# Attention probabilities in two halves: one signal per half of a score row, and row sums added by TensorE before a single inversion

## What was changed

The exponentials of a step are always two ScalarE instructions of 512 columns, each with its own signal and its own partial row sum; the transposes of a half wait for the signal of that half alone. The partial sums of a pair are kept in a table of two halves (zeroed once, since a prompt tile has one half only). At the end of a pair two accumulating matmuls with the identity add and turn that table in place of the transpose of the inverses, and one VectorE reciprocal takes the place of ScalarE's copy out of PSUM. The VectorE reciprocal of every step is gone.

```diff
@@ -693,11 +693,6 @@
 
             return [u for u in range(UNITS) if last_step[u] + (4 if u in SPLIT else 3) == n and (u in (2, 3)) in soon]
 
-        def tile_of(n):
-
-            b, tiles = steps[n]
-            return slice(b % 3 * 4 + tiles[0], b % 3 * 4 + tiles[-1] + 1)
-
         def half_place(n, h):
 
             k, x = (0, h) if is_prompt(n) else (4 * h, steps[n][1][0] % 2)
@@ -714,7 +709,7 @@
         pT_hi = [m.sb(f"pT_hi{s}", [P, 8, 2 * P], F32R) for s in range(2)]
         pT_lo = [m.sb(f"pT_lo{s}", [P, 8, 2 * P], F32R) for s in range(2)]
         neg_max = m.sb("neg_max", [P, 2, 2])
-        row_sum, inv_sum, inv_row = m.sb("row_sum", [P, 4]), m.sb("inv_sum", [P, 2, N_TILES]), late.inv_row
+        row_sum, inv_row = m.sb("row_sum_by_half", [P, 2, 2, N_TILES]), late.inv_row
         inv_as_rows = (slice(0, 2 * N_TILES), slice(0, P))
         o_low = m.sb("o_low", [V_DIM, 2, 2 * P])
         o_out = late.o_out
@@ -749,10 +744,10 @@
         t_done, t_hi_done, t_lo_done = m.sem("b_t_done"), m.sem("b_t_hi_done"), m.sem("b_t_lo_done")
         o_done, inv_done, o_low_copied, o_added = (
             m.sem("b_" + x) for x in ("o_done", "inv_done", "o_low_copied", "o_added"))
-        inv_turned, inv_copied = m.sem("b_inv_turned"), m.sem("b_inv_copied")
+        sums_turned = m.sem("b_sums_turned")
         o_stored = [m.sem(f"b_o_stored{s}") for s in range(2)]
         inv_stored, o_late_stored = late.inv_stored, late.o_late_stored
-        window_step = m.sem("b_window_step")
+        window_step, sums_zeroed = m.sem("b_window_step"), m.sem("b_sums_zeroed")
 
 
 
@@ -821,7 +816,7 @@
                         sp.wait_ge(o_done, UNITS * i + 2 * b + 2)
                         load_v(sp.snap((2 * i + 2 + head) * 2 * V_DIM), head)
                     if b == BLOCKS - 1:
-                        sp.wait_ge(inv_copied, i + 1)
+                        sp.wait_ge(inv_done, i + 1)
                         heads = bass.ds(2 * i if last else sp.snap(2 * i), 2)
                         sp.dma_start(dram["inv"][heads, :].rearrange("h (t p) -> (h t) p", p=P), inv_row[:, :]).then_inc(inv_stored, 16)
                     sp.wait_ge(o_added, UNITS * i + 2 * b + 2)
@@ -838,6 +833,7 @@
         def _(pool):
 
             clear_numbers(pool, used_by_project)
+            pool.memset(row_sum[:, :, :, :], 0.0).then_inc(sums_zeroed, 1)
             pool.memset(u_in[:, :], 0.0).then_inc(window_step, 1)
             steps, loads = 1, 0
             pool.wait_ge(table_loaded[1], 16)
@@ -909,21 +905,19 @@
                 tiles = steps[n][1]
                 act.wait_ge(t_done, HALVES * i + 2 * max(n - 1, 0))
                 act.wait_ge(max_done, STEPS * i + n + 1)
-                width = 2 * BLK // len(tiles)
-                for x, t in enumerate(tiles):
-                    last = act.activation(probs[:, n % 2, x * width:(x + 1) * width], ps_s[n % 2][:, x * width:(x + 1) * width],
-                                          ACT.Exp, bias=neg_max[:, n % 2, x:x + 1], accum_out=row_sum[:, t:t + 1])
-                last.then_inc(exp_done, 1)
+                if n == 0:
+                    act.wait_ge(sums_turned, i)
+                for x in range(2):
+                    t, half = (tiles[x], 0) if is_prompt(n) else (tiles[0], x)
+                    column = steps[n][0] % 3 * 4 + t
+                    act.activation(probs[:, n % 2, x * BLK:(x + 1) * BLK], ps_s[n % 2][:, x * BLK:(x + 1) * BLK], ACT.Exp,
+                                   bias=neg_max[:, n % 2, x * (len(tiles) - 1):x * (len(tiles) - 1) + 1],
+                                   accum_out=row_sum[:, half, steps[n][0] // 3, column:column + 1]).then_inc(exp_done, 1)
 
             def copy_low(i, unit):
                 act.wait_ge(o_done, UNITS * i + unit + 1)
                 act.wait_ge(o_added, UNITS * i + max(unit - 1, 0))
                 act.activation(o_low[:, unit % 2, :], ps_unit[unit][V_DIM:P, :], ACT.Copy).then_inc(o_low_copied, 1)
-
-            def copy_inverses(i):
-                act.wait_ge(inv_turned, i + 1)
-                act.wait_ge(inv_stored, 16 * i)
-                act.activation(inv_row[:, :], ps_q[inv_as_rows], ACT.Copy).then_inc(inv_copied, 1)
 
             def round_keys(i, blocks=range(3)):
                 for blk in blocks:
@@ -956,12 +950,12 @@
                 copy_low(i, UNITS - 2)
                 if not last:
                     round_keys(i + 1, (2,))
-                copy_inverses(i)
                 copy_low(i, UNITS - 1)
 
             round_keys(0, (0,))
             round_q(0, 0)
             round_keys(0, (1, 2))
+            act.wait_ge(sums_zeroed, 1)
             with act.Fori(0, PAIRS - 1) as i:
                 step(i)
             step(PAIRS - 1, last=True)
@@ -1000,22 +994,23 @@
 
             def maximum(i, n):
                 count = len(steps[n][1])
-                dve.wait_ge(exp_done, STEPS * i + max(n - 1, 0))
+                dve.wait_ge(exp_done, 2 * STEPS * i + 2 * max(n - 1, 0))
                 dve.wait_ge(s_done, STEPS * i + n + 1)
                 nc.vector.tensor_reduce(neg_max[:, n % 2, 0:count], ps_s[n % 2][:, :].rearrange("p (x c) -> p x c", x=count),
                                         op=ALU.max, axis=AX.X, negate=True).then_inc(max_done, 1)
 
             def rest_probsT(i, n):
-                unit, tiles = unit_of[n], slice(steps[n][1][0], steps[n][1][-1] + 1)
-                dve.wait_ge(exp_done, STEPS * i + n + 1)
-                if n == 0:
-                    dve.wait_ge(inv_turned, i)
-                nc.vector.reciprocal(inv_sum[:, steps[n][0] // 3, tile_of(n)], row_sum[:, tiles]).then_inc(inv_done, 1)
+                unit = unit_of[n]
                 for h in range(2):
                     dve.wait_ge(t_hi_done, HALVES * i + 2 * n + h + 1)
                     at = half_place(n, h)
                     nc.vector.tensor_tensor(pT_lo[unit % 2][at], ps_t[h][:, :].rearrange("p (k t) -> p k t", t=P),
                                             f32(pT_hi[unit % 2][at]), ALU.subtract).then_inc(t_lo_done, 1)
+
+            def invert_sums(i):
+                dve.wait_ge(sums_turned, i + 1)
+                dve.wait_ge(inv_stored, 16 * i)
+                nc.vector.reciprocal(inv_row[:, :], ps_q[inv_as_rows]).then_inc(inv_done, 1)
 
             def divide(i, unit):
 
@@ -1072,6 +1067,7 @@
                     rest_q(i + 1, 0)
                     rest_keys(i + 1, (0, 1))
                 divide(i, UNITS - 2)
+                invert_sums(i)
                 if not last:
                     rest_keys(i + 1, (2,))
                 divide(i, UNITS - 1)
@@ -1098,7 +1094,7 @@
                 if b or not isinstance(i, int) or i:
                     pe.wait_ge(q_rotated, BLOCKS * i + b)
                 if b == 1:
-                    pe.wait_ge(inv_copied, i)
+                    pe.wait_ge(inv_done, i)
                 if head == 0:
                     pe.wait_ge(q_loaded[blk], 32)
                 for k in range(QT_):
@@ -1118,7 +1114,7 @@
                 elif n == first_step[2]:
                     pe.wait_ge(kr_rest_loaded, 64)
                 pe.wait_ge(q_lo_done, BLOCKS * i + b + 1)
-                pe.wait_ge(exp_done, STEPS * i + max(n - 1, 0))
+                pe.wait_ge(exp_done, 2 * STEPS * i + 2 * max(n - 1, 0))
                 for x in range(2):
                     t, key = (tiles[x], S_SAMPLE) if is_prompt(n) else (tiles[0], x * BLK)
                     rows, cols = slice(t * P, (t + 1) * P), slice(key, key + BLK)
@@ -1128,7 +1124,7 @@
 
             def transpose_probs(i, n):
                 for h in range(2):
-                    pe.wait_ge(exp_done, STEPS * i + n + 1)
+                    pe.wait_ge(exp_done, 2 * STEPS * i + 2 * n + h + 1)
                     pe.wait_ge(t_lo_done, HALVES * i + max(2 * n + h - 1, 0))
                     for k in range(4):
                         last = nc.tensor.transpose(ps_t[h][:, k * P:(k + 1) * P],
@@ -1175,10 +1171,13 @@
                     key_block(i + 1, 0)
                     key_block(i + 1, 1)
                 outputs(i, UNITS - 2)
-                pe.wait_ge(inv_done, STEPS * i + STEPS)
+                pe.wait_ge(exp_done, 2 * STEPS * i + 2 * STEPS)
                 pe.wait_ge(q_rotated, BLOCKS * i + (BLOCKS if last else BLOCKS + 1))
                 pe.wait_ge(o_added, UNITS * i + UNITS - 2)
-                nc.tensor.transpose(ps_q[inv_as_rows], inv_sum[:, :, :].rearrange("p h t -> p (h t)"), ident[:, :]).then_inc(inv_turned, 1)
+                for half in range(2):
+                    last_half = nc.tensor.matmul(ps_q[inv_as_rows], row_sum[:, half, :, :].rearrange("p h t -> p (h t)"), ident[:, :],
+                                                 start=half == 0, stop=half == 1)
+                last_half.then_inc(sums_turned, 1)
                 if not last:
                     key_block(i + 1, 2)
                 outputs(i, UNITS - 1)
```

## What the kernel has to compute

```python
def block(args):
    qn, qr = args
    sc = (jnp.einsum('bqhd,bkhd->bhqk', qn, k_nope, preferred_element_type=jnp.float32)
          + jnp.einsum('bqhd,bkd->bhqk', qr, k_rope, preferred_element_type=jnp.float32)) * scale
    p = jax.nn.softmax(sc, axis=-1)
    return jnp.einsum('bhqk,bkhd->bqhd', p.astype(v.dtype), v)
```

## Where the time went without the edit

| what | value |
| --- | --- |
| median of 3 executions | 1306.43 us (1303.58 to 1306.99) |
| the profiled execution | 1306.65 us, span 1304.8 us |
| transposes of the probabilities on TensorE | first at 236.2 us, last at 570.4 us |
| 300 to 550 us, each stretch of 50 us | TensorE busy 47.74 to 48.70, VectorE 39.17 to 40.61, ScalarE 32.76 to 34.40 |
| exponentials, `probs<-ps_scores`, 96 | 93.5 us busy on ScalarE |
| rounding `pT_hi`, 160 | 87.1 us busy on ScalarE |
| rests `pT_lo`, 160 | 101.5 us busy on VectorE |
| maxima `neg_max`, 80 | 97.7 us busy on VectorE |

### Profiler output for the unedited kernel

One profiled execution on the slowest core, in us unless ns is written; L12 is line 12 of the kernel. 1 busy time (PEld: TensorE's weight loads), 2 busy tenths in 40 slices (PEclk: granted clock), 3 DMA queues, 4 the chain that ended last, 5 costly groups with the idle time before them and its releaser, 6 DMA issues. The chain is left out here.

```text
span 1304.8 us, 21729 instructions
## 1 busy us (share of the span) xinstructions
PE 1169.1 (90%) x7322; PEld 1054.1 (81%) x7322; DVE 921.6 (71%) x1538; ACT 687.1 (53%) x1191; POOL 377.1 (29%) x437
## 2 busy tenths in 40 slices
PE   5999998789999999989999925999999999999960
PEld 4999997678888888877888715999999999999950
DVE  7655534587877788776566884777777777777738
ACT  4222223566666666662222233667766666776636
POOL 1322210256430000002222132333444343334317
PEclk9999999999999999989999956999999999999985
DMA  8244476832321013038555715888888888888738
GB/s 302 87 165 164 147 240 224 252 119 87 96 64 50 8 35 118 13 107 236 180 162 168 252 65 187 264 274 273 261 280 276 271 289 278 266 255 283 209 83 335
DMA packets 161363, 242.24 MB, mean 186 GB/s; under 512 B 13248, under 2 KB 123424, under 8 KB 161312
## 3 DMA queue, kind: packets, MB, share of 16 engines
q1 hardware_dynamic: 151456, 206.97, 47.4%
q0 software_dynamic: 9856, 34.61, 10.1%
HBM read 179.37 MB, written 62.18 MB: 185 GB/s over the span
## 5 line engine op out<-in xcount | busy, mean ns | idle before, releaser
L2263 PE MATMUL ps_gate_up<-xT_hi_lo,w_hi 128*128 128x384 f32 x896 | 262.9, 357 | 1.4 <-DVE xT_hi_lo L2192 1.4
L2264 PE MATMUL ps_gate_up<-xT_hi_lo,w_lo 128*128 128x192 f32 x896 | 225.2, 251 | 0.0
L2264 PEld LDWEIGHTS ps_gate_up<-xT_hi_lo,w_lo 128*128 128x128 f32 x896 | 171.6, 192 | 0.6
L2263 PEld LDWEIGHTS ps_gate_up<-xT_hi_lo,w_hi 128*128 128x128 f32 x896 | 169.6, 189 | 2.4 <-issue 1.7
L2187 DVE TENSOR_TENSOR w_lo<-w_raw,w_hi 128x2048 fp32r<-128x2048 f32 x63 | 143.8, 2282 | 0.0
L1005 DVE TENSOR_REDUCE neg_max<-ps_scores 128x1 f32<-128x1024 f32 (+1 forms) x80 | 97.7, 1221 | 49.2 <-PE ps_scores L76 48.5
L905 ACT ACTIVATE pT_hi<-ps_probsT 128x512 fp32r<-128x512 f32 x160 | 87.1, 596 | 72.6 <-PE ps_probsT L1134 72.2
L2127 ACT ACTIVATE w_hi<-w_raw 128x2048 fp32r<-128x2048 f32 x62 | 118.4, 1910 | 0.0
L2044 POOL TENSOR_TENSOR d_wait_carrier<-d_zero 128x1 f32<-128x1 f32 x78 | 37.3, 478 | 274.2 <-PE ps_xT L2253 144.7
L1017 DVE TENSOR_TENSOR pT_lo<-ps_probsT,pT_hi 128x512 fp32r<-128x512 f32 x160 | 101.5, 674 | 4.4 <-ACT pT_hi L905 4.3
L914 ACT ACTIVATE probs<-ps_scores,neg_max 128x1024 f32<-128x1024 f32 (+1 forms) x96 | 93.5, 979 | 20.6 <-DVE neg_max L1005 20.3
(11 more groups left out here) (311 smaller groups left out, 3246.5 us busy)
## 6 DMA issues: line engine op xcount, KB each, us to landing
w_raw<-in_w_down SPq DMA_DIRECT2D x32, 1024.0 KB, 6.2
hen_windows_then_w_o_raw<-in_w_gate SPq DMA_DIRECT2D x16, 1024.0 KB, 5.4
hen_windows_then_w_o_raw<-in_w_up SPq DMA_DIRECT2D x16, 1024.0 KB, 5.4
w_raw<-in_w_gate SPq DMA_DIRECT2D x16, 1024.0 KB, 10.3
w_raw<-in_w_up SPq DMA_DIRECT2D x16, 1024.0 KB, 9.2
scratch_x<-x SPq DMA_DIRECT2D x24, 512.0 KB, 2.7
scratch_v<-v_out SPq DMA_DIRECT2D x12, 512.0 KB, 5.8
v_hi_lo<-scratch_v SPq DMA_DIRECT2D x8, 768.0 KB, 4.7
```

The source lines that it names most:

```text
L2263: nc.tensor.matmul(ps[:, 0:2 * N], w_hi[chunk][:, at], xT[:, k, :], start=k == 0, stop=False)
L2264: nc.tensor.matmul(ps[:, 0:N], w_lo[chunk][:, at], xT[:, k, 0:N], start=False, stop=False)
```

## On the chip

The edit hardly moved the run time (-0.22%).

| | kernel before | full change |
| --- | --- | --- |
| median | 1306.51 us (17 runs) | 1302.89 us (17 runs) |
| profiled execution, span | 1306.65 us, 1304.8 us | 1304.99 us, 1303.2 us |
| first transpose of the probabilities to the last | 236.2 to 570.4 us | 235.4 to 565.9 us |

The ratio is 0.9978, with a 95% interval of [0.9969, 0.9988]: 2.9 us faster (1.6 to 4.1). The forecast was 6 us faster; 1302.89 us lies inside its range of 1295.5 to 1306.5 us, but the gain is about half of the forecast one.

The account below looks back on a forecast made before the run. TensorE was taken to pace the attention stage. Exponential waits (6 to 8 us) and VectorE's reciprocals (1.6 us) summed to 8 to 10 us, cut to 6 for reopening gaps: 1300.5 us, range 1295.5 to 1306.5.

Parts of the forecast that it names:

- TensorE paces the stage and its gaps ahead of the transposes are what can be won: Attention stage: TensorE idles only in short gaps, 15.2 us awaiting exponentials and 17.4 us awaiting VectorE's rests; all else runs beside.
- What a wait yields: TensorE's waits for exponentials: first half 0.42 us earlier, less 0.16 us before the second, wins 0.26 us; prompt step 0.5 us.
- gaps that are closed reopen in part: Attention stage: some closed gaps reopen at the next wait, so 6 us is taken of the 8 to 10.
- How many waits there are: Ahead of TensorE's transposes: 23 waits for the exponentials, mostly of sample steps, together worth 6 to 8 us.
- 1.6 us for VectorE's reciprocals in 16 waits put down to its rests: VectorE loses a 0.149 us reciprocal per step; overlap leaves 0.1 us in each of 16 waits, 1.6 us won.
- Second matmul and PSUM reciprocal at the pair's end: Pair ends: four of each, hidden by the key projections, estimated to cost under 1 us.
- The way to the other side: Second half, 0.24 us later, holds following rounding and transposes; ScalarE's 0.2 us half on path, about 1312 us; slower: 0.07.

## Afterwards

### Why the forecast gain was twice the measured one

The change made the kernel 2.9 us faster (1306.51 to 1302.89 us in the medians, ratio 0.9978 [0.9969, 0.9988]) and 4.6 us faster (2.5 to 6.5) when it was run again; 6 us had been forecast. The main cause of the gain is that TensorE turns the first half of a row of exponentials while ScalarE still makes the second. With only that changed, the kernel took 5.0 us less than before (3.4 to 6.5), and the steady third pair of heads took 83.98 us instead of 85.06. With all of the change, but the transposes waiting for both halves, the kernel was 4.8 us slower than before (3.1 to 6.5). The forecast was twice the gain for three reasons: it took the same stops of TensorE twice from the profile and so counted too many (it put 6 to 8 us on them, the steady pair gives 4.3 to 4.6 us), it took 1.6 us for VectorE that never came, and it held the new pair's end to be hidden, which takes 0.63 us of TensorE's own time at three of the four pair ends, 1.9 us. Step by step:

- **TensorE paces the stage and its gaps ahead of the transposes are what can be won: right.** By starts on TensorE, the waits ahead of the transposes of the third pair fell from 2.83 to 1.53 us.
- **What a wait yields, 0.26 us in a sample step and 0.5 us in a prompt step: right for the prompt step, too much for the sample step.** In a waiting sample step the first half was turned 0.83 us after the exponential began instead of 1.33, and the second half then cost about 0.24 us (0.16 us had been taken): 0.18 us of waiting and 0.06 us of a restarted series. Seen from the exponential that is 0.26 us won. Seen from TensorE, with the halves alone changed, the three waiting sample steps of the third pair won only 0.27, 0.17 and 0.11 us, mostly as the exponential itself began later relative to TensorE's work: gaps that are closed reopen in part, as the forecast had allowed for. The last step of a pair, a prompt step, gained 0.74 us ahead of its first transpose and paid 0.23 us behind it, 0.5 us net. The four waits gave 1.08 us, 0.27 us each. That this mean is the forecast 0.26 us is luck: a prompt step is among the four, and 0.07 us of each comes from TensorE's program (below).
- **How many waits there are: wrong.** The forecast took 23 waits for the exponentials, 6 to 8 us, beside 16 for VectorE's rests. By starts on TensorE there were 17 in the whole stage before, four in a steady pair, 16.3 us in all. The view of the tile counts the idle time of the weight loads and that of the matmuls one beside the other, so one stop can stand in it twice. 16 to 17 waits at 0.27 us are 4.3 to 4.6 us.
- **1.6 us for VectorE's reciprocals in 16 waits put down to its rests: wrong, nothing came.** Those were waits for the exponentials: at each of the 17 stops the first transpose started 0.12 us (in the last pair 0.05 us) after the exponential's accumulator read ended, and at least 0.45 us after the needed rest. The kernel before with the halves alone and the full change with one transpose at the pair's end differ in the 80 small reciprocals (and in who empties PSUM at the pair's end), and took 83.98 and 83.93 us for the third pair. What looked like a gain from VectorE is one of TensorE's program: in the kernel before, at the stops of the looped pairs, an `ALU_OP` of TensorE's sequencer (0.03 us) stood between the end of the exponential's read and the first weight load. With the two waits in the other order it was not there, the start came 0.05 us after the read instead of 0.12 us, and the third pair took 0.29 us less. The halves bring this with them without the diff showing it: with the halves alone the start came 0.05 us after the read at every stop of the third pair, with no `ALU_OP` between. It is a part of the 1.08 us above, so that turning the halves separately gives about 0.8 us of it.
- **Second matmul and PSUM reciprocal at the pair's end, under 1 us and hidden by the key projections: wrong.** Key projections run on TensorE too, so they hide no work of TensorE; what they do hide is VectorE's reciprocal of 24x128, 0.94 us. The two float32 matmuls ran as four instructions, and the piece from last output product to second key product went from 0.46 to 1.09 us at three pair ends, 1.9 us. At the last one TensorE waits for a rest of VectorE behind the sums anyway, and only 0.07 us came on top. With the one transpose back in the full change, the stretch between two pairs (from the last step's first transpose to the next pair's first) fell from 12.85 to 12.20 us and the time from first transpose to first transpose of the third pair from 84.53 to 83.93 us. The times of the whole kernel do not resolve this: 4.3 us less (2.7 to 5.9) with the one transpose, 4.6 us less (2.5 to 6.5) with the two matmuls.
- **The way to the other side, that the later second half holds up what follows (about 1312 us): it did not come.** The second half cost its 0.24 us only at the stops, where the first half had won more; elsewhere in the third pair its transposes follow the first four at the usual 0.11 us.

VectorE's reciprocal in the full change stands where VectorE has slack:

```profile
405.36 0.94 DVE L1013 RECIPROCAL inv_row<-ps_q 24x128 f32<-24x128 f32 x1
406.62 0.68 DVE L1030 TENSOR_TENSOR k_lo<-ps_scores,k_hi 64x512 fp32r<-64x512 f32 x1 [0.32 <-ACT k_hi L926]
```

The idle 0.32 us behind it shows that VectorE waits for ScalarE there anyway.

In the trace the one transpose added about 0.11 us (0.46 us less the usual 0.12 and 0.23 us of its neighbours), the two matmuls about 0.74 us, 0.37 us each or 3.4 times as much. Each matmul ran as two instructions, and the four start about 0.11 us apart, as transposes in a series do; the rest of the 0.74 us lies in longer gaps to the products ahead of them and behind them. Why a plain product costs 3.4 times a transpose here was not shown.

The pieces add up for the steady pair: -1.08 us from the halves (0.29 us of it from the sequencer's `ALU_OP`, by the run with the swapped waits) and +0.63 us from the sums make -0.45 us, and -0.53 us was measured. From the first to the last transpose of the stage the four pairs took 1.20, 0.67, 0.53 and 1.28 us less, 3.7 us in all; when the full change was run again it was 0.09, 0.52, 0.55 and 1.30 us, 2.5 us. The fourth figure is larger because the last pair's end lies behind its last transpose. The first pair varies by 1.1 us between two runs of one kernel, with GpSimd at work beside; how its share comes about was not isolated. The profiled executions cannot settle the whole: the last transpose came 4.5 us earlier (570.4 to 565.9 us) but the end only 1.6 us earlier, and what lies behind the last transpose took 734.4 to 737.3 us in the eight profiled executions. ScalarE's longer exponentials (15.6 us more busy time) cost nothing that shows beyond the wait for the second half.

### What to carry to other kernels

Handing over a tile in halves pays only at the consumer's real stops: count them by start-to-start gaps on the consumer, check at each which producer ended last, and subtract the new stop before the second half (here 0.50 us gross at a sample step, 0.11 to 0.27 us net). Work moved onto the pacing engine is not hidden by other work of the same engine, only where that engine would have waited anyway: here two float32 matmuls in place of one transpose gave back 0.63 us at three pair ends and 0.07 us at the fourth, although the engines freed by it had nothing on the path. When several semaphores are awaited, look in the trace for what stands between the signal that comes last and the instruction; the order in the source did not settle it here, as the same swap won 0.07 us at a stop in the loop and lost 0.06 us behind it.

### What the runs showed of the hardware beyond that

- In the kernel before, an `ALU_OP` of TensorE's sequencer (0.03 us, at the source line of the second wait) stood between the end of the exponential's read and the first weight load at all 13 stops of the looped pairs, and the load started 0.12 us after that end; at the four stops of the last pair nothing stood between, and it was 0.05 us. With the two waits swapped it was 0.05 us in the looped pairs, with nothing between, and 0.11 us at the four stops of the last pair, with an `EVENT_SEMAPHORE` (0.05 us) between. Where an instruction stood between, the profile put the wait of the weight load down to VectorE's rest, although in the kernel before the needed rest had come at least 0.45 us before the load: 17.4 us of idle time stood under VectorE's rests in the kernel before, 6.8 us with the waits swapped.
- A series of four transposes that started again after a wait took 0.06 us more than four in a running series, beside the wait itself: the second of them started 0.165 us after the first instead of 0.109 us (steps 1 and 12 of the third pair, full change).
- Four copies of 128x192 on VectorE took 4.16 us together in the first pair, where GpSimd was adding, and 0.76 us in the third, where it was idle. In the first pair two of them took 1.93 and 1.92 us and ended about 0.1 us after a GpSimd addition ended; the other two took 0.20 and 0.35 us, as in the third pair. (Start us, us, and the number merged at the end of the line.)

```profile
267.65 1.91 POOL L860 TENSOR_TENSOR hen_windows_then_w_o_raw<-hen_windows_then_w_o_raw 128x1039 f32<-128x1039 f32 x1 [4.50 <-DMA hen_windows_then_w_o_raw<-in_inv_count]
267.75 4.16 DVE L1253 COPY wq_wide<-wq_raw 128x192 f32<-128x192 f32 x4
269.65 1.93 POOL L868 TENSOR_TENSOR hen_windows_then_w_o_raw<-hen_windows_then_w_o_raw 128x1037 f32<-128x1037 f32 x1
...
441.66 0.76 DVE L1253 COPY wq_wide<-wq_raw 128x192 f32<-128x192 f32 x4
```

The two long copies lasted as long as GpSimd's two additions beside them. That they waited for these is the author's reading of the times alone, and this may be a source of the scatter in the first pair; no run took GpSimd's work away.
